# One block of 3 MB per expert: gate, up and down weights in a single transfer, with the buffer given back as a whole

### What does this kernel compute?

```python
def step(y, args):
    tok, wt, e = args
    xb = x_pad[tok]
    hid = jax.nn.silu(xb @ w_gate[e]) * (xb @ w_up[e])      # 1024 x 256 each
    return y.at[tok].add((hid @ w_down[e]) * wt[:, None]), None   # 256 x 1024
```

### What does the change do?

The host concatenates the three weights of each expert along the free axis to one array `w_expert` of 64 x 128 x 6144 fp32, so that a partition's piece is 24 KB. For five of the six homes one transfer of 3 MB fetches it, on one semaphore, after the second products of the expert that held the home before. The sixth home lies in two places, and is fetched with two transfers (2 MB and 1 MB) on the same semaphore. TensorE waits for the whole block ahead of the first products.

```diff
-            landed_at[r] = 16 + (landed_at[before[r]] if r in before else 0)
+            landed_at[r] = (32 if BUFFER[v] == 5 else 16) + (landed_at[before[r]] if r in before else 0)
...
-        loads = sorted([(last_step[before[r]], 0, x, "gate_up") for x, r in enumerate(load_order) if r in before]
-                       + [(last_step[before[r]] + 1, 1, x, "down") for x, r in enumerate(load_order) if r in before])
+        loads = sorted((last_step[before[r]], x) for x, r in enumerate(load_order) if r in before)
...
-            for i, n in enumerate(("w_gate", "w_up")):
-                sp.dma_start(raw[slot_of[r]][:, i, :], a[n][0].rearrange("e (p k) n -> e p (k n)", k=KD)[e]).then_inc(s_raw[slot_of[r]], 16)
...
+        def load_gate_up(sp, e):
+            sp.dma_start(raw[5].rearrange("p i n -> p (i n)"), a["w_expert"][e, :, 0:4096]).then_inc(s_raw[5], 16)
+        def load_down(sp, e):
+            sp.dma_start(Wd[5].rearrange("p c n -> p (c n)"), a["w_expert"][e, :, 4096:6144]).then_inc(s_raw[5], 16)
+        def load_expert(sp, e, r):
+            if slot_of[r] == 5:
+                load_gate_up(sp, e)
+                load_down(sp, e)
+            else:
+                sp.dma_start(blocks[slot_of[r]], a["w_expert"][e]).then_inc(s_raw[slot_of[r]], 16)
...
-            for _, _, x, what in loads:
+            for _, x in loads:
                 r = load_order[x]
-                if what == "gate_up":
-                    number(x)
-                    sp.wait_ge(E["gu"], last_step[before[r]] + 1)
-                    load_gate_up(sp, expert[x], r)
-                else:
-                    sp.wait_ge(E["dn"], last_step[before[r]] + 1)
-                    load_down(sp, expert[x], r)
+                number(x)
+                sp.wait_ge(E["dn"], last_step[before[r]] + 1)
+                load_expert(sp, expert[x], r)
...
-                        pe.wait_ge(s_wd[slot_of[r]], landed_at[r])
...
-                        pe.wait_ge(s_raw[slot_of[r]], 2 * landed_at[r])
+                        pe.wait_ge(s_raw[slot_of[r]], landed_at[r])
```

More of the change, by code:

```diff
@@ L905, in build @@
         down_at = [X0 + 4096, X0 + 10240, X0 + 16384, R0 + 4096, G0 + 4096, K0 + WORK - 3072]
-        raw = [sb(f"gate_up{b}", o, [P, 2, 2048])[:, :, :] for b, o in enumerate(gu_at)]
-        Wd = [sb(f"down{b}", o, [P, 2, D])[:, :, :] for b, o in enumerate(down_at)]
+        blocks = [sb(f"expert{b}", o, [P, 6144])[:, :] for b, o in enumerate(gu_at[:5])]
+        raw = [v[:, 0:4096].rearrange("p (i n) -> p i n", i=2) for v in blocks] + [sb("gate_up5", gu_at[5], [P, 2, 2048])[:, :, :]]
+        Wd = [v[:, 4096:6144].rearrange("p (c n) -> p c n", c=2) for v in blocks] + [sb("down5", down_at[5], [P, 2, D])[:, :, :]]
         osb_t = sb("rows_out", G0 + 6144, [P, 2, D])
@@ L923, in build @@
         s_raw = [sem(f"s_raw{b}") for b in range(NSLOT)]
-        s_wd = [sem(f"s_wd{b}") for b in range(NSLOT)]
         xg_f = [sem(f"s_xg{b}") for b in range(2)]
@@ L983, in gather @@
                                          bounds_check=S - 1, oob_is_err=False).then_inc(xg_f[s % 2], 16)
-        def load_gate_up(sp, e, r):
-            for i, n in enumerate(("w_gate", "w_up")):
-                sp.dma_start(raw[slot_of[r]][:, i, :], a[n][0].rearrange("e (p k) n -> e p (k n)", k=KD)[e]).then_inc(s_raw[slot_of[r]], 16)
-        def load_down(sp, e, r):
-            sp.dma_start(Wd[slot_of[r]], a["w_down"][0].rearrange("e (p c) n -> e p c n", c=2)[e]).then_inc(s_wd[slot_of[r]], 16)
+        def load_gate_up(sp, e):
[8 more added lines that the diff above has]
+                sp.dma_start(blocks[slot_of[r]], a["w_expert"][e]).then_inc(s_raw[slot_of[r]], 16)
         def middle_sync(sp):
@@ L1008, in middle_sync @@
             sp.wait_ge(M["wo_done"], 4 * NT)
[L1009 to L1012, removed]
+            load_expert(sp, 0, 0)
+            load_expert(sp, 1, 1)
         def middle_gpsimd(pool):
@@ L1506, in experts_sync @@
             number(3)
-            load_gate_up(sp, expert[3], load_order[3])
-            load_down(sp, expert[3], load_order[3])
+            load_expert(sp, expert[3], load_order[3])
             sp.wait_ge(M["stored"], 16 * NT)
@@ L1511, in experts_sync @@
             number(5)
-            load_gate_up(sp, expert[5], load_order[5])
+            load_gate_up(sp, expert[5])
             sp.wait_ge(E["list"], 4)
@@ L1516, in experts_sync @@
             number(4)
[L1517 to L1521, removed]
-            for _, _, x, what in loads:
-                r = load_order[x]
-                if what == "gate_up":
-                    number(x)
-                    sp.wait_ge(E["gu"], last_step[before[r]] + 1)
-                    load_gate_up(sp, expert[x], r)
-                else:
-                    sp.wait_ge(E["dn"], last_step[before[r]] + 1)
-                    load_down(sp, expert[x], r)
+            load_expert(sp, expert[4], load_order[4])
+            load_down(sp, expert[5])
+            load_expert(sp, 2, 2)
+            for _, x in loads:
+                r = load_order[x]
+                number(x)
+                sp.wait_ge(E["dn"], last_step[before[r]] + 1)
+                load_expert(sp, expert[x], r)
             x_of = {x: last_step[r] for x, r in enumerate(load_order)}
@@ L1573, in down @@
                     pe.wait_ge(M["dn_out"], 2)
-                for r, _, _, _ in steps[s]:
-                    if first_step[r] == s:
-                        pe.wait_ge(s_wd[slot_of[r]], landed_at[r])
                 if s:
@@ L1713, in overflow_sync @@
                     e = sp.value_load(order[0:1, bass.ds(r, 1)], min_val=0, max_val=NE - 1)
-                    for i, n in enumerate(("w_gate", "w_up")):
-                        sp.dma_start(raw[last6[4]][:, i, :], a[n][0].rearrange("e (p k) n -> e p (k n)", k=KD)[e]).then_inc(V["gate_up"], 16)
-                    sp.dma_start(Wd[last6[4]], a["w_down"][0].rearrange("e (p c) n -> e p c n", c=2)[e]).then_inc(V["down"], 16)
+                    sp.dma_start(raw[last6[4]].rearrange("p i n -> p (i n)"), a["w_expert"][e, :, 0:4096]).then_inc(V["gate_up"], 16)
+                    sp.dma_start(Wd[last6[4]].rearrange("p c n -> p (c n)"), a["w_expert"][e, :, 4096:6144]).then_inc(V["down"], 16)
                     sp.wait_ge(V["stored"], 16 * j + 16)
@@ L1755, in overflow_tensor @@
                     pe.wait_ge(V["dve"], 6 * j + XT_IN)
-                    pe.wait_ge(V["gate_up"], 32 * j + 32)
+                    pe.wait_ge(V["gate_up"], 16 * j + 16)
                     for k in range(KD):
@@ L2071 @@
 _INS = ["x", "p", "g_mix", "w_in", "cmp_pos_k", "cmp_w1_k", "cmp_b1_k", "cmp_w2_k", "cmp_pos_v", "cmp_w1_v", "cmp_b1_v",
-        "cmp_w2_v", "w_branch_a", "w_branch_b", "w_out", "g_ffn", "w_router", "router_bias", "w_gate", "w_up", "w_down",
+        "cmp_w2_v", "w_branch_a", "w_branch_b", "w_out", "g_ffn", "w_router", "router_bias",
         "ws_gate", "ws_up", "ws_down", "g_ple", "w_ple_gate", "w_ple", "g_final"]
@@ L2082 @@
     arrays["in_cst"] = constants()[0]
+    arrays["in_w_expert"] = np.concatenate([np.asarray(inputs[n]).reshape(NE, P, KD * EH) for n in ("w_gate", "w_up", "w_down")], axis=2)
     a = {n[3:]: nc.dram_tensor(n, v.shape, mybir.dt.from_np(v.dtype), kind="ExternalInput").ap() for n, v in arrays.items()}
```

### What does the profiler show before the change?

How to read it: one execution, slowest core, us unless ns; L and a number is a source line. 1 busy time by engine, 2 the same in 40 slices (tenths; PEclk the granted TensorE clock), 3 DMA queues, 4 the chain that set the end, 5 groups by cost and what they waited for, 6 DMA issues and landing times.

```text
span 1174.9 us, 19004 instructions
## 1 busy us (share of the span) xinstructions
PE 1109.4 (94%) x7570; PEld 654.2 (56%) x7571; DVE 457.6 (39%) x1026; ACT 286.4 (24%) x642; POOL 286.9 (24%) x215
## 2 busy tenths in 40 slices
PE   6999999999998989989999999999998899989796
PEld 5888787767776879654333433334343333433375
DVE  5244655545446733542223421212221211111787
ACT  5123333333336510031111111111111111111523
POOL 5522524342333520010111111111111112110043
PEclk9999999999999989989999999999999989989898
DMA  9921222221213430669999999999999999998771
GB/s 297 241 54 37 73 55 73 55 54 54 56 37 111 123 118 37 251 248 413 406 420 415 421 422 424 418 410 419 407 420 405 407 408 406 405 396 315 311 315 71
DMA packets 118072, 305.67 MB, mean 260 GB/s; under 512 B 21688, under 2 KB 79712, under 8 KB 92128
## 3 DMA queue, kind: packets, MB, share of 16 engines
q1 hardware_dynamic: 105856, 270.88, 60.3%
q0 software_dynamic: 12128, 33.57, 7.2%
HBM read 288.69 MB, written 26.21 MB: 268 GB/s over the span
## 4 chain that ended last, share of the span: by engine, by line
PE 72%; DMA 9%; SPq 7%; issue 6%; DVE 2%; POOLq 1%; POOL 1%; ACT 1%; DVEq 0%; ACTq 0%
PE bank L1467 17%; PE bank L457 16%; PE bank L1491 8%; DMA sb_gate_up<-in_w_up 7%; SPq L988 5%; PE bank L1083 4%; PE bank L1073 4%; PE bank L466 3%; PE bank L490 3%; PE bank L521 3%; DMA sb_down<-in_w_down 3%; PE bank L1457 2%; PE bank L503 2%; PE bank L1108 2%; SPq L992 2%
## 5 line engine op out<-in xcount | busy, mean ns | idle before, releaser
L1467 PE MATMUL bank<-sb_gate_up,sb_xgT 128*32 128x512 f32 (+2 forms) x2144 | 304.9, 610 | 19.3 <-DMA sb_gate_up<-in_w_up 19.3
L1467 PEld LDWEIGHTS bank<-sb_gate_up,sb_xgT 128*32 128x32 f32 (+2 forms) x2144 | 96.2, 119 | 196.1 <-issue 193.0
L457 PE MATMUL bank<-sb_x_hl,sb_w_hl 128*128 128x512 f32 x768 | 189.1, 398 | 1.0 <-DVE sb_x_hl L578 1.0
L457 PEld LDWEIGHTS bank<-sb_x_hl,sb_w_hl 128*128 128x128 f32 x768 | 140.4, 188 | 47.6 <-issue 17.0
L1491 PE MATMUL bank<-sb_down,sb_work 128*32 128x512 f32 (+2 forms) x1072 | 153.0, 595 | 2.8 <-DMA sb_down<-in_w_down 1.6
L1549 POOL DMA_INDIRECT expert_rows<-sb_rows_out,sb_work x42 | 43.3, 1032 | 459.6 <-DVE sb_rows_out L1627 439.9
L241 POOL TENSOR_TENSOR sb_w_hl<-sb_r,sb_w_hl 128x1024 fp32r<-128x1024 f32 x54 | 131.2, 2432 | 59.7 <-ACT sb_w_hl L1196 45.0
L1637 DVE TENSOR_TENSOR sb_work<-sb_work,bank 128x256 f32<-128x256 f32 x42 | 17.7, 423 | 274.3 <-ACT sb_work L1673 274.3
L1491 PEld LDWEIGHTS bank<-sb_down,sb_work 128*32 128x32 f32 (+2 forms) x1072 | 46.5, 116 | 79.2 <-issue 76.5
L1673 ACT ACTIVATE sb_work<-bank 128x256 f32<-128x256 f32 x42 | 16.2, 386 | 302.7 <-PE bank L1467 302.7
L656 DVE CUSTOM_DVE_ANT_0 sb_h<-bank,sb_bias 128x128 f32<-128x128 f32 (+3 forms) x96 | 43.3, 488 | 112.3 <-PE bank L490 111.8
(11 more groups left out here) (258 smaller groups left out, 1324.7 us busy)
## 6 DMA issues: line engine op xcount, KB each, us to landing
sb_gate_up<-in_w_gate SPq DMA_DIRECT2D x64, 1024.0 KB, 19.8
sb_gate_up<-in_w_up SPq DMA_DIRECT2D x64, 1024.0 KB, 27.9
sb_down<-in_w_down SPq DMA_DIRECT2D x64, 1024.0 KB, 28.8
sb_r<-in_w_in SPq DMA_DIRECT2D x34, 512.0 KB, 3.8
sb_rows<-expert_rows SPq DMA_DIRECT2D x6, 2048.0 KB, 16.3
sb_r<-in_w_out SPq DMA_DIRECT2D x8, 512.0 KB, 3.7
sb_rows<-expert_rows SPq DMA_DIRECT2D x3, 1024.0 KB, 8.7
sb_h<-in_x SPq DMA_DIRECT2D x4, 512.0 KB, 5.2
```

Of the source, the lines that this page charges most:

```text
L457: last = nc.tensor.matmul(out[:, :], w6_hl[:, slot_at[n], zw, k, :], x_hl[:, zx, k, :], start=k + i == 0, stop=k == KD - 1 and i == 2)
L1467: last = nc.tensor.matmul(bank[BH][rows, :], xgT[:, k, rows], gate_up[slot_of[r]][:, :, k, :], start=k == 0, stop=k == KD - 1)
```

### How fast was the old version?

| what | value |
|---|---|
| time, median of 3 runs (range) | 1177.87 us (1176.14 to 1178.73) |
| profiled execution: its own time, its span | 1176.71 us, 1174.9 us |
| TensorE busy | 1109.4 us, 94% |
| mean granted TensorE clock | 0.977 |
| TensorE idle ahead of L1467, ended by a transfer of gate and up | 19.3 us |
| transfers of expert weights | 192 of 1 MB; medians from issue to landing 19.8, 27.9, 28.8 us (gate, up, down) |
| DMA over the span | 305.67 MB, mean 260 GB/s |

### Faster or slower?

Change in run time: +16.3%.

| | before | after |
|---|---|---|
| time, median (range) | 1177.24 us (1176.14 to 1178.73, 4 runs) | 1369.88 us (1365.98 to 1374.39, 4 runs) |
| ratio, 95% interval | 1 | 1.1634 (1.1611 to 1.1657) |
| span of the profiled execution | 1174.9 us | 1372.6 us |
| TensorE busy | 1109.4 us | 1145.8 us |
| mean granted TensorE clock | 0.977 | 0.911 |

The kernel became 16% slower: 193 us, where 11 us had been forecast. It moves the same bytes, at a lower rate. The page of the changed kernel shows where: three rows over 40 equal slices of 34 us, the granted clock and the DMA engines' busy share in tenths, and GB/s.

What follows compares the result with a forecast made beforehand. The prediction took the DMA engines as the expert stage's bound: 1178 + 16 (early gap) + 2.5 (whole-block wait) - 5 (larger pieces) = 1191 us, put at 1189 as row traffic fills some of the gap; range 1170 to 1208.

Steps and rivals of the forecast that it cites:

- The DMA engines were taken as the bound: Expert stage from 530 us on: engines always busy, 410 GB/s, so a stretch with nothing to fetch costs nearly its full length.
- no further gap: Expert stage after the release at 571.24 us: each release brings work before the last has landed, so nothing more is added.
- the second release: Early expert stage: the next release after 557 us, expected at 571.24 us, with one expert lasting to about 567: 4 us more.
- The early gap of the engines: Start of the expert stage: 12 us with little to fetch before 557 us, then 4 us before 571.24 us; 16 us in sum.
- The wait for a whole block: End of the kernel: the last first products wait for one down weight of 1 MB more, 2.5 us.
- The larger pieces: Expert stage transfers: about 5 ns for a packet, two thirds of which go; 1%, some 5 us of 500 us gained.
- The way to a faster kernel: Expert stage: a third of the packets and completions raises the rate by 5%, 25 us, giving 1171 us; chance of faster 0.25.

### Why was the prediction wrong?

The prediction was 1189 us, with a range of 1170 to 1208; measured are 1369.88 us. The direction was right, the size and the mechanism behind it were not.

The main cause: the late release closes a loop. Experts are worked off in steps, and their weights pass through six homes (buffers of 3 MB). TensorE makes the first products (gate and up) of a step, then the second products (down) of the step before, then the first products of the next step. A home released behind the second products is free just ahead of the first products of the next step, and twelve of the 58 refills bring an expert for exactly those. Each of the ten steps concerned waits until the load has landed, 11.0 us for one block, and only then works on towards the second products that let the next load go. One such step takes 27.7 us where it took 14.0, and by the start of step 12, 148 of the 198 us between the two profiled spans are lost. With release and waits put back, and the block array kept in transfers of 2 and 1 MB, the kernel took 1174.04 us; with the release of gate and up alone moved, in the kernel before, it took 1318.53 us (one run), 141 of the 193 us.

- The DMA engines were taken as the bound, so that only a gap in their work costs time. In the kernel before both sides were full in the first 60 us of the stage: DMA at a share of 1.00 and 410 GB/s, and TensorE busy for 58.68 us, with 0.6 us of waits for weights up to step 12. In the changed kernel neither was: from 650 to 710 us the DMA share was 0.55 at 218 GB/s, and TensorE was busy for 33.57 of 60 us. The bound is a chain of issue, landing, first products and second products, in which each waits for the other.
- "From there each release brings work before the last has landed, so I expect no further gap": this is the step that failed. It counted what a release puts into the queue and did not ask how soon that expert is needed. It took the second release from the kernel before, at 571.24 us; it came at 584.97 us, as TensorE waited until 569.57 us for the refill issued at 558.57. Nor did it ask how many homes circulate. Two of the six hold experts that were loaded ahead and are used only in steps 12 and 20, so that four circulate when the stage begins. With those two used in steps 2 and 4, and nothing of the change taken back, the kernel took 1233.23 instead of 1369.88 us; the same order left the kernel before at 1181.09, against 1176.63.
- The early gap of the engines, 16 us, was sized about right for a kernel without the loop: where the homes circulate and pieces are 8 KB, the first 60 us of the stage move 298 GB/s instead of 395, a gap of 15 us. That such a gap appears in the end time in full is not shown; TensorE was as busy in that window as without it.
- The wait for a whole block was priced at 2.5 us, once, at the end. It is paid in every step of the loop, and at the start of later ones. With the release alone moved, the landing that a step waits for is about 8 us, and the kernel takes 1318.53 us; with the whole block waited for as well, in three transfers with pieces of 8 KB, it is 11 us, and the kernel takes 1370.67 us. These 52 us are the difference of two runs; the longer wait with an early release was not run.
- The larger pieces were priced at a gain of 5 us. With pieces of 16 KB for gate and up and the early release the kernel gained 0.3% (0.2 to 0.5%), 3 us, which fits the sign and the size. In the changed kernel one transfer with pieces of 24 KB and three with 8 KB give the same time, 1369.88 and 1370.67 us. The forecast left out that the large ones hold up other traffic: in the order that lets homes circulate, one transfer with 24 KB costs 29 us more than three with 8 KB, and TensorE waits 43.8 us for gathered rows instead of not at all.
- The clock was not in the sum. TensorE waits 11 us in each step of the loop, and the granted clock is 0.73 on the mean from 650 to 710 us; the first products that follow a wait take 8.4 to 10.0 us instead of 7.00. Over the ten steps that is 23 us, which with 125 us of waits makes up the 148 us.
- The way to a faster kernel, a rate 5% higher, did not show: one piece of 24 KB takes 912 ns (median) and three of 8 KB take 927, a saving of 1.6%.

What is not settled: the 50 us lost behind step 12 in the changed kernel. The trace says where they lie, and not why all of them arise. TensorE is busy 14 us longer (457.0 instead of 442.9 us, at a mean granted clock of 0.92 instead of 0.97), and idle 36 us longer: it waits 28.4 us for gathered rows and 31.0 us for blocks, against 20.3 us for weights before. With three transfers and pieces of 8 KB the gather waits go, but the waits for blocks there grow to 52.4 us. The total stays all the same, since the last of three transfers is issued 1.2 us behind the second products instead of 0.2, and the ten waits up to step 12 make 136.1 us instead of 125.0. Why blocks come late behind step 12, where each refill is released three or four steps ahead, was not tried.

### What carries over to other kernels?

Before a release is moved, list for each refill how many steps lie between the end of the old use and the start of the new one, and put the landing time beside it. Here a refill without a whole step between cost its full landing, 11 us, on the critical path, though the DMA engines were half idle. Count only the buffers that circulate: data loaded ahead and used late takes a buffer out of the ring. When both the engine and the transfers are half busy, look for a loop between them before looking for a bound in either.
